# Later modulation rows of layer one: the bank turned in 32x32 blocks on VectorE, one product in place of four transpositions

## The chip, the cores and the metric

The kernel runs on one core of one Trainium2 chip. The metric is the device time of one execution in microseconds (us). The chip's engines work on their own instruction streams, each strictly in the order written, and meet only at semaphores: TensorE (PE in the profile; its weight loads are PEld), VectorE (DVE), ScalarE (ACT), GpSimd (POOL), and SyncE (SP), which issues the weight transfers.

## The reference, cut to what matters

Two trunk layers work on 256 context and 256 latent tokens of width 1024, in float32. Each layer has a mixer and a SwiGLU part, each behind a normalisation with a modulation: shifts, scales and gates that come from one vector for the latent tokens (`c`) and one for the context tokens (`c_ctx`). The change touches only how these modulation values are formed:

```python
sh1, sc1, g1, sh2, sc2, g2 = (m[:, None, :] for m in jnp.split(jax.nn.silu(c) @ mod_w[i] + mod_b[i], 6, axis=-1))
ch1, cs1, cg1, ch2, cs2, cg2 = jnp.split(jax.nn.silu(c_ctx) @ mod_w[i] + mod_b[i], 6, axis=-1)
hl = rms_norm(x, norm_mix[i]) * (1.0 + sc1) + sh1
hc = rms_norm(xc, norm_mix[i]) * (1.0 + cs1) + ch1
```

So per layer there are 6144 modulation values for each of two vectors. They come out of the products as rows (two rows, values along the free axis), and are needed as columns (value n on partition n mod 128), since the kernel keeps channels on partitions.

## The kernel before, in words

Everything is one program, written out by hand for each engine; the order of an engine's work is the order of its code, and the only thing that holds an instruction back is a semaphore wait in front of it. Weights stream from memory through a ring of three 1 MB slots; a slot is loaded again when TensorE has used it.

The modulation of the first layer is made in twelve pieces of 512 values. The first four stand at the start. The later eight (q = 0 to 7, called late) are spread over the layer's input projections, because their weights share the ring: each has two half products (`late_half`, numbers 2q and 2q+1). `LATE_AT` says behind which group of which stage each half stands: halves 0 to 5 in the six groups of the stage `xbc`, 6 in `small0`, 7 to 9 in `qk0`, 10 to 12 at the end of `v0`, 13 to 15 in `r0`.

One late piece goes through these steps:

- `late_half(2q)` and `late_half(2q+1)` on TensorE: four chunks of the contraction each write two rows into bank 4 of PSUM, at partitions 0, 32, 64 and 96. So the bank has four pairs of rows, the parts of the sum, and each part is 512 values long.
- `late_copy(q)` on ScalarE copies the bank to SBUF (`late_row`, 128 x 512, which is part of `wide_sb`).
- `late_columns(q)` on TensorE turns it with four full transpositions of 128 x 128 into bank 5. It is called at the head of the next even half, so a half product waits behind it in TensorE's stream; q = 4 and q = 7 have calls of their own, at the head of `ssd` and ahead of `gla`.
- `late_taken(q)` on VectorE adds the four parts (a reduction) and then the bias, into `mod`.

What stands around them on VectorE: in `xbc` it does the convolution of each of the twelve tiles (`taps`, one scaling and four multiply-adds of 128 x 512), then `evac`, a copy of an earlier tile's transposition, then what `besides` hangs on the tile's number; on tile 2 that is `token_sums`, four sums of 128 x 1024 for the products of a later stage. In the stages `qk0`, `v0` and `r0` it forms sums of weights as soon as a slot has landed (`added_weights`), and adds up outputs (`unit_added`).

The constant `pick` is 128 x 128; before, row t has its one at column t mod 32, and only its first two columns are used, by the first four pieces.

Of the kernel before, what the change touches and what calls it, by code (L numbers as in the profile page):

```python
# [7 lines left out]
P = 128  # L8
# [84 lines left out]
def constants():  # L93

    t = np.arange(P)[:, None]
    x = np.arange(P)[None, :]
    out = np.zeros((P, NCONST, P), np.float32)
    out[:, CI["ident"]] = t == x
    out[:, CI["ones"]] = 1
    out[:, CI["le"]] = t <= x  # L100
    out[:, CI["ge"]] = t >= x
    out[:, CI["gt"]] = t > x
    out[:, CI["lt"]] = t < x
    for b in range(LEV):
        same = (t >> b) == (x >> b)
        high = ((x >> b) & 1) == 1
        out[:, CI["lvl0"] + b] = same & np.where(high, t <= x, t > x)
        out[:, CI["lvl1"] + b] = same & np.where(high, t < x, t >= x)
    out[:, CI["lvl0"] + LEV] = t <= x
    out[:, CI["lvl1"] + LEV] = t >= x  # L110
    near = near_masks()
    for d in DIRS:
        out.reshape(P, -1)[:, CI[f"msk{d}"] * P:CI[f"msk{d}"] * P + NEAR * 32] = near[d]

    out[:, CI["pick"]] = (t % 32) == x
    return out


# [232 lines left out]
def backbone(nc, x_in, w_in, cols_in, rows_in, gate_in, const_in, out):  # L351
    plan = make_plan()
    ctx = ExitStack()
    with ctx:
# [27 lines left out]
        def cm(name, i=0):  # L382
            return const[:, CI[name] + i, :]
# [4 lines left out]
        def cl(name, i=0, n=1):  # L388
            return cols[:, COLS[name][0] + i:COLS[name][0] + i + n]
# [356 lines left out]
        def latent_tile(d, k):  # L746
# [17 lines left out]
            gla_qk gla_scores gla_taken gla_zeroed h_ready hidden k_tok k_tok1 k_tr k_tr1 l2_ln l2_mul l2_rs  # L764
            l2_sq l2_sum merged gated_last mix_rs mix_transposed mixed banks_zeroed mod_columns mod_copied mod_rows mod_taken mod1_used rows_copied rows_spread rs scaled
            square square_used ssd_bc ssd_diag ssd_dt ssd_exp ssd_masked ssd_p ssd_pair ssd_r ssd_seg ssd_summed ssd_x ssd_y
            dt_copied dt_turned late_rows late_copied late_columns late_taken summed neg_eg beta_lanes inv_zeroed z_done z_taken z_ready
            """.split()}

        conv_sems = {stage: {n: sem(f"{n}_{stage}") for n in "conv padded silu tr tr_taken".split()}  # L770
# [142 lines left out]
        def _(pe):  # L913
# [29 lines left out]

            def late_columns(q):

                pe.wait_ge(S["late_copied"], q + 1)
                if q > 0:
                    pe.wait_ge(S["late_taken"], q)
                for t in range(4):
                    last = nc.tensor.transpose(psum[:, 5, t * P:(t + 1) * P], late_row[:, t * P:(t + 1) * P], ident)  # L950
                last.then_inc(S["late_columns"], 1)

            def between(stage, g):

# [991 lines left out]
        def _(act):  # L1946
            link, own = in_order(act, steps["act"])

            def f(o, i, func, **kw):
                return nc.scalar.activation(o, i, func, **kw)  # L1950
# [8 lines left out]
                f(mod_row[:, q * 512:(q + 1) * 512], psum[:, b % 4, :], ACT.Copy).then_inc(s_drained[b % 4], 1)  # L1959
                act.wait_ge(s_drained[b % 4], b // 4 + 1)  # L1960

            def late_copy(q):
                act.wait_ge(S["late_rows"], q + 1)
                if q > 0:
                    act.wait_ge(S["late_columns"], q)
                own(f(late_row, psum[:, 4, :], ACT.Copy).then_inc(S["late_copied"], 1), S["late_copied"])

            def mod1_copy(q, bank):

                act.wait_ge(S["mod_rows"], q + 1)  # L1970
# [44 lines left out]
            def conv_stage(stage):  # L2015
# [46 lines left out]
                def besides(t):  # L2062
                    if stage == "qkv" and t == 4:
                        gdn_edges()
                    if stage == "qkv" and t in (17, 19, 21, 23):
                        l2_scales(t - 17)
                    if stage == "qkv" and 13 <= t < 29 and t % 2 == 1:
                        l2_squares(t // 2 - 6)
                    if stage == "xbc" and t in (3, 7, 11):
                        late_copy(t // 4)  # L2070

                for t in range(2 * first):
                    b = out_of(stage, t // 2, t % 2)
# [109 lines left out]
            def keys_and_queries():  # L2183
                first_copied("qk0", 0)
                for g in range(4):
                    unit_copied("qk0", g)
                    if g % 2 == 0:
                        late_copy(3 + g // 2)
                    if g == 0:
                        load_tables(LOG_EXP)  # L2190
                        act.wait_ge(S["dt_raw"], 1)
                        log1p_exp_neg_abs(tmp128, dt, S["dt_ln"])
                        act.dma_start(gate, gate_in).then_inc(s_gate, 16)

            def gla():
# [1 line left out]
                unit_copied("v0", 2)  # L2197
                gate_logs(3)
                unit_copied("v0", 3)
                late_copy(5)  # L2200
                mixed("ssd", 8, 0, lambda t: cl("ssd_norm", t), mixT, T)
                first_copied("r0", 0)
                for g in range(4):
                    unit_copied("r0", g)
                    if g % 2 == 0:
                        late_copy(6 + g // 2)

                def square_sums(p):

# [380 lines left out]
        def _(dve):  # L2590
# [3 lines left out]
            def tt(o, a, b, op):  # L2594
                return V.tensor_tensor(o, a, b, op)  # L2595
# [4 lines left out]
            def ts(o, a, s1, s2, op0, op1=None):  # L2600
                return V.tensor_scalar(o, a, s1, s2, op0, op1) if op1 else V.tensor_scalar(o, a, s1, None, op0)
# [4 lines left out]
            def bc(a, axis, n):  # L2606
                sh = list(a.shape)
                sh.insert(axis, n)
                return a.unsqueeze(axis).to_broadcast(sh)
# [13 lines left out]
            def four_rows(bank):  # L2623
                return psum[:, bank, :].rearrange("p (t c r) -> p t r c", c=4, r=32)[:, :, 0:2, :]

            def late_taken(q):
                at = 4 * (MOD_FIRST + q)
                dve.wait_ge(S["late_columns"], q + 1)
                m = mod[:, 0, at:at + 4]
                link(V.tensor_reduce(m, four_rows(5), AX_X, ALU.add))  # L2630
                own(tt(m, m, bc(cl("mod_b", at, 4), 2, 2), ALU.add).then_inc(S["late_taken"], 1), S["late_taken"])

            def mod1_taken(q):
                dve.wait_ge(S["mod_columns"], q + 2)
# [23 lines left out]
            def conv_stage(stage):  # L2658
# [37 lines left out]
                def besides(t):  # L2696
                    if t >= 2 and stage == "xbc":
                        evac(t - 2)
                    if stage == "qkv" and t in (4, 6):
                        added_weights("qkv", 2 + t // 2)  # L2700
                    if stage == "qkv" and t in KEYS_SCALED:
                        l2_scaled(KEYS_SCALED[t])
                    if stage == "qkv" and t == 6:
                        dve.wait_ge(S["edge"], 2)
                        own(ts(neg_eg, eg, -1.0, None, ALU.mult).then_inc(S["neg_eg"], 1), S["neg_eg"])
                    if stage == "xbc" and t in (6, 9):
                        late_taken(t // 9)
                    if stage == "xbc" and t == 2:
                        token_sums(HEAD_SIDES, "mix0", 0, 1)
# [122 lines left out]
            def gla():  # L2832
                def key_taken(h):
                    dve.wait_ge(S["k_tr"], h + 1)
                    own(copy(k_tok0[:, :, h * P:(h + 1) * P], psum[:, 6 + h % 2, :].rearrange("p (a b) -> p a b", a=TT)).then_inc(S["k_tok"], 1), S["k_tok"])
# [4 lines left out]
                gate_taken(3)  # L2840
                unit_added("v0", 3)
                added_weights("r0", 0)
                late_taken(5)
                key_taken(0)
                added_weights("r0", 1)
                unit_added("r0", 0)
                key_taken(1)
                added_weights("r0", 2)
                unit_added("r0", 1)
                late_taken(6)  # L2850
# [1 line left out]
                added_weights("r0", 3)  # L2852
                unit_added("r0", 2)
                key_taken(3)
                unit_added("r0", 3)
                late_taken(7)
                ffn_gain(0)
# [124 lines left out]
            def added_weights(stage, j):  # L2982

                block, a = unit_weights(stage, j)
                s1, s2, s3, s4 = (unit_sums(stage, j)[:, m, :].rearrange("p (c n) -> p c n", n=P) for m in range(4))
                dve.wait_ge(s_w[(block - FIRST) % RING], 16 * ((block - FIRST) // RING + 1))
                if j > SEVENS[stage][0] + 1:
                    dve.wait_ge(U["products"], PRODUCT["p4", stage, j - 2])
                link(tt(s1, a[:, 0, :, 1, :], a[:, 1, :, 1, :], ALU.add))
                link(tt(s2, s1, a[:, 0, :, 0, :], ALU.subtract))  # L2990
                tt(s3, a[:, 0, :, 0, :], a[:, 0, :, 1, :], ALU.subtract)
                tt(s4, a[:, 1, :, 0, :], s2, ALU.subtract).then_inc(U["sums"], 1)
                dve.wait_ge(U["sums"], unit_no(stage, j) + 1)
# [278 lines left out]
            def skips(heads):  # L3272
                for h in heads:
                    sl = slice(h * SSD_P, (h + 1) * SSD_P)
                    link(ts(y0[:, :, sl], x0[:, :, sl], row_bc[:, ROWV["dskip"] + h:ROWV["dskip"] + h + 1], None, ALU.mult))
# [2 lines left out]
            late_taken(2)  # L3278
            added_weights("qk0", 1)
            unit_added("qk0", 0)  # L3280
            dve.wait_ge(S["dt_turned"], 1)
            own(tt(dt, psum[:, 7, 0:128].rearrange("p (a b) -> p a b", a=TT), bc(row_bc[:, 0:32], 1, TT), ALU.add).then_inc(S["dt_raw"], 1), S["dt_raw"])
            added_weights("qk0", 2)
# [5 lines left out]
            added_weights("qk0", 3)  # L3289
            unit_added("qk0", 2)  # L3290
            late_taken(3)
            skips(range(8, SSD_H))
            unit_added("qk0", 3)
            ssd()
# [158 lines left out]
```

## Time and profile before

| what | value |
|---|---|
| median of 3 runs | 1893.02 us (1892.48 to 1896.28) |
| span of the profiled execution | 1896.1 us |
| time of the slowest run, 0.2 us over that span | 1896.28 us |
| TensorE busy | 1817.7 us (96%) |
| VectorE busy | 1151.5 us (61%) |
| ScalarE busy | 639.7 us (34%) |
| TensorE transpositions of the late pieces (line 950) | 32 |

The span runs from the first to the last instruction. The page does not say which of the three runs it was taken from; the slowest one is the nearest to the span, and is used here as the profiled execution's own time. A row of the timeline gives the start of an instruction or of a run of like ones, their length, the engine, the line of the kernel, the tiles written and read, the shapes and the count, and in brackets how long the engine was idle before it and what released it. A product in float32 appears as two MATMUL records (two passes), a transposition as one. In the names of a product the operand that streams stands first, then the one that is loaded as weights.

### The profile page before, as it was taken

How to read it: one execution, taken by the hardware profiler on the slowest of the kernel's cores; microseconds unless marked ns; L12 is line 12 of the kernel's file. 1: busy time of each engine (PE TensorE's matmuls, PEld its weight loads, DVE VectorE, ACT ScalarE, POOL GpSimd, SP SyncE). 2: the span in 40 equal slices, each digit the busy share in tenths (PEclk: the TensorE clock that was granted, in tenths of full speed). 3: DMA queues.
4: the chain of work that ended last, by engine and by line, in shares of the span. 5: the costliest groups of instructions: out<-in, count | busy, mean ns of one | idle time of the engine just before them, and what ended most of it. 6: DMA issues, size and time to landing. Idle time of an engine off the chain costs nothing. (4 is left out here: it accounts for less than half of the span.)

```text
span 1896.1 us, 35060 instructions
## 1 busy us (share of the span) xinstructions
PE 1817.7 (96%) x14372; PEld 1441.3 (76%) x14372; DVE 1151.5 (61%) x2295; ACT 639.7 (34%) x1474; POOL 127.8 (7%) x122
## 2 busy tenths in 40 slices
PE   6999999999998999999999999999989998999997
PEld 2447777886667868888888878887765666999997
DVE  2653676523788453345544377776858878866765
ACT  3221223633552021111100043675255787122210
POOL 0000232000000100000000000001211111000000
PEclk9999999998999999999999999999989999999999
DMA  7433201134311222222222232122235201345442
GB/s 302 177 117 136 90 23 45 67 134 156 135 47 35 93 85 70 86 89 90 89 85 91 75 107 94 67 77 81 90 104 183 74 5 66 134 136 176 156 167 101
DMA packets 28174, 195.99 MB, mean 103 GB/s; under 512 B 3020, under 2 KB 4301, under 8 KB 5870
## 3 DMA queue, kind: packets, MB, share of 16 engines
q1 hardware_dynamic: 27970, 193.61, 28.9%
q8 instruction: 114, 1.87, 0.4%
q14 instruction: 46, 0.38, 0.1%
q10 hardware_dynamic: 44, 0.14, 0.0%
HBM read 192.69 MB, written 1.05 MB: 102 GB/s over the span
## 5 line engine op out<-in xcount | busy, mean ns | idle before, releaser
L1950 ACT ACTIVATE ws_sb<-psum 128x256 f32<-128x256 f32 (+4 forms) x446 | 186.7, 420 | 856.8 <-PE psum L915 821.1
L915 PE MATMUL psum<-arena_sb,ws_sb 128*128 128x256 f32 (+3 forms) x2208 | 378.0, 324 | 3.0 <-ACT ws_sb L1950 1.3
L915 PEld LDWEIGHTS psum<-arena_sb,ws_sb 128*128 128x128 f32 (+1 forms) x2208 | 317.1, 183 | 42.8 <-issue 15.0
L915 PE MATMUL psum<-hT_sb,ring_sb 128*128 128x256 f32 (+3 forms) x1344 | 326.1, 390 | 2.0 <-ACT hT_sb L1950 1.1
L915 PEld LDWEIGHTS psum<-hT_sb,ring_sb 128*128 128x128 f32 (+1 forms) x1344 | 228.9, 189 | 80.3 <-issue 56.6
L2595 DVE TENSOR_TENSOR ws_sb<-ws_sb,psum 128x256 f32<-128x256 f32 (+2 forms) x310 | 121.3, 400 | 188.2 <-ACT ws_sb L1950 88.4
L915 PE MATMUL psum<-arena_sb,ring_sb 128*128 128x256 f32 (+1 forms) x1168 | 213.7, 333 | 3.0 <-ACT arena_sb L1950 1.7
L915 PEld LDWEIGHTS psum<-arena_sb,ring_sb 128*128 128x128 f32 x1168 | 183.4, 191 | 22.0 <-DVE ws_sb L2595 2.4
L2595 DVE TENSOR_TENSOR ws_sb<-ring_sb 128x512 f32<-128x512 f32 (+1 forms) x166 | 116.8, 704 | 120.3 <-PE psum L915 68.2
L915 PE MATMUL psum<-ring_sb,hT_sb 128*128 128x256 f32 (+4 forms) x1024 | 168.4, 347 | 0.1
L915 PEld LDWEIGHTS psum<-ring_sb,hT_sb 128*128 128x128 f32 (+1 forms) x1024 | 136.0, 174 | 36.7 <-issue 16.0
L2598 DVE SCALAR_TENSOR_TENSOR ws_sb<-ws_sb,cols_sb 128x512 f32<-128x512 f32 (+1 forms) x176 | 123.8, 703 | 19.4 <-ACT ws_sb L1950 13.5
L915 PE MATMUL psum<-arena_sb 128*32 128x32 f32 (+2 forms) x1552 | 108.8, 242 | 5.0 <-DVE arena_sb L2595 3.5
L915 PEld LDWEIGHTS psum<-arena_sb 128*32 128x32 f32 (+1 forms) x1552 | 96.0, 138 | 14.8 <-DVE arena_sb L2595 4.3
L3350 POOL TENSOR_TENSOR wide_sb<-wide_sb 128x512 f32<-128x512 f32 (+1 forms) x20 | 24.9, 1244 | 994.9 <-ACT wide_sb L1950 994.6
L915 PE MATMUL psum<-const_sb,arena_sb 64*128 64x256 f32 (+5 forms) x576 | 84.5, 392 | 5.7 <-ACT ws_sb L1950 2.0
L2595 DVE TENSOR_TENSOR arena_sb<-ws_sb 128x256 f32<-128x256 f32 (+1 forms) x84 | 30.1, 359 | 87.3 <-ACT ws_sb L1950 85.8
L915 PE MATMUL psum<-hT_sb,ws_sb 128*128 128x256 f32 (+1 forms) x416 | 81.1, 338 | 1.5 <-ACT ws_sb L1950 1.5
L915 PEld LDWEIGHTS psum<-const_sb,arena_sb 64*128 64x128 f32 (+3 forms) x576 | 45.7, 176 | 41.8 <-issue 26.3
L915 PEld LDWEIGHTS psum<-hT_sb,ws_sb 128*128 128x128 f32 x416 | 67.4, 191 | 8.7 <-ACT ws_sb L1950 2.5
L915 PE MATMUL psum<-ws_sb 128*32 128x32 f32 (+4 forms) x1872 | 65.9, 215 | 0.6 <-issue 0.6
L1950 ACT ACTIVATE arena_sb<-psum 128x512 f32<-128x512 f32 (+1 forms) x69 | 38.9, 563 | 80.5 <-PE psum L915 78.1
(217 smaller groups left out, 2279.2 us busy)
## 6 DMA issues: line engine op xcount, KB each, us to landing
ring_sb<-w SPq DMA_DIRECT2D x146, 1024.0 KB, 4.9
hT_sb<-w SPq DMA_DIRECT2D x16, 1024.0 KB, 5.0
arena_sb<-w SPq DMA_DIRECT2D x8, 1024.0 KB, 18.4
ring_sb<-w SPq DMA_DIRECT2D x8, 768.0 KB, 4.3
xT_sb<-x SPq DMA_DIRECT2D x2, 2048.0 KB, 9.6
const_sb<-consts SPq DMA_DIRECT2D x1, 2048.0 KB, 10.5
y<-xT_sb SPq DMA_DIRECT2D x1, 1024.0 KB, 4.8
ring_sb<-w SPq DMA_DIRECT2D x2, 256.0 KB, 4.0
```

Of the source, the lines that this page charges most:

```text
L915: return nc.tensor.matmul(o, l, r, start=start, stop=stop, **kw)
L1950: return nc.scalar.activation(o, i, func, **kw)
L2595: return V.tensor_tensor(o, a, b, op)
L2598: return V.scalar_tensor_tensor(out=o, in0=a, scalar=sc, in1=b, op0=op0, op1=op1)
L3350: G_.tensor_tensor(wide[:, 2, lo:T], wide[:, 2, lo:T], wide[:, c % 2, lo:T], ALU.add).then_inc(S["square_used"], 1)
```

## The change

The bank is no longer copied by ScalarE and transposed by TensorE. VectorE turns it straight from PSUM in blocks of 32 x 32 into `late_row` (`late_turned`): in each block the two rows become two columns. One ordinary product on TensorE then takes these 32 columns (two of each of the sixteen blocks) as the streaming operand and `pick` as weights. `pick` now has its ones wherever row and column agree modulo 32, so the product adds the four parts and leaves the sum on all four groups of 32 partitions. VectorE picks from each group what belongs there and adds the bias, in four additions on 32 partitions each that do not wait for each other, in place of a reduction and an addition.

`late_copy` goes from ScalarE with all its eight calls. The eight calls of `late_turned` are placed in VectorE's code by hand.

```diff
-    out[:, CI["pick"]] = (t % 32) == x
+    out[:, CI["pick"]] = (t % 32) == (x % 32)
...
             def late_columns(q):
 
-                pe.wait_ge(S["late_copied"], q + 1)
+                pe.wait_ge(S["late_turned"], q + 1)
                 if q > 0:
                     pe.wait_ge(S["late_taken"], q)
-                for t in range(4):
-                    last = nc.tensor.transpose(psum[:, 5, t * P:(t + 1) * P], late_row[:, t * P:(t + 1) * P], ident)
-                last.then_inc(S["late_columns"], 1)
+                mm(psum[:, 5, 0:32].rearrange("p (b r) -> p b r", r=2), cm("pick"),
+                   late_row.rearrange("p (b r) -> p b r", r=32)[:, :, 0:2]).then_inc(S["late_columns"], 1)
...
-            def late_copy(q):
-                act.wait_ge(S["late_rows"], q + 1)
-                if q > 0:
-                    act.wait_ge(S["late_columns"], q)
-                own(f(late_row, psum[:, 4, :], ACT.Copy).then_inc(S["late_copied"], 1), S["late_copied"])
...
-                    if stage == "xbc" and t in (3, 7, 11):
-                        late_copy(t // 4)
...
             def late_taken(q):
                 at = 4 * (MOD_FIRST + q)
                 dve.wait_ge(S["late_columns"], q + 1)
-                m = mod[:, 0, at:at + 4]
-                link(V.tensor_reduce(m, four_rows(5), AX_X, ALU.add))
-                own(tt(m, m, bc(cl("mod_b", at, 4), 2, 2), ALU.add).then_inc(S["late_taken"], 1), S["late_taken"])
+                parts = psum[:, 5, 0:32].rearrange("p (t u r) -> p t u r", u=4, r=2)
+                for u in range(4):
+                    rows_ = slice(32 * u, 32 * u + 32)
+                    ins = tt(mod[rows_, 0, at:at + 4], parts[rows_, :, u], bc(cl("mod_b", at, 4)[rows_], 2, 2), ALU.add)
+                own(ins.then_inc(S["late_taken"], 1), S["late_taken"])
+
+            def late_turned(q):
+
+                dve.wait_ge(S["late_rows"], q + 1)
+                if q > 0:
+                    dve.wait_ge(S["late_columns"], q)
+                own(V.transpose(late_row, psum[:, 4, :]).then_inc(S["late_turned"], 1), S["late_turned"])
...
+                    if stage == "xbc" and t in (3, 7, 11):
+                        late_turned(t // 4)
                     if stage == "xbc" and t in (6, 9):
                         late_taken(t // 9)
...
                 added_weights("r0", 0)
+                late_turned(5)
                 late_taken(5)
                 key_taken(0)
                 added_weights("r0", 1)
                 unit_added("r0", 0)
                 key_taken(1)
+                late_turned(6)
...
                 key_taken(3)
+                late_turned(7)
                 unit_added("r0", 3)
...
             unit_added("qk0", 0)
+            late_turned(3)
             dve.wait_ge(S["dt_turned"], 1)
...
             late_taken(3)
+            late_turned(4)
             skips(range(8, SSD_H))
```

VectorE in the stage `xbc`, before: the last of the four sums of `token_sums`, the convolution of tile 3, the copy of an earlier tile, and the start of tile 4.

```order
L2595 TENSOR_TENSOR xT_sb<-hT_sb,xT_sb 128x1024 [waits h_ready,dve_step]
L2601 TENSOR_SCALAR ws_sb<-ws_sb,cols_sb 128x512 [waits silu_xbc,bank_drained3,up_sides]
L2598 SCALAR_TENSOR_TENSOR ws_sb<-ws_sb,cols_sb 128x512 [waits dve_step] x4
L2604 COPY arena_sb<-psum 128x4x128 [waits tr_xbc,conv_xbc]
L2601 TENSOR_SCALAR ws_sb<-ws_sb,cols_sb 128x512 [waits silu_xbc,bank_drained0,tr_taken_xbc]
```

The same place of the changed kernel:

```order
L2581 TENSOR_TENSOR xT_sb<-hT_sb,xT_sb 128x1024 [waits h_ready,dve_step]
L2587 TENSOR_SCALAR ws_sb<-ws_sb,cols_sb 128x512 [waits silu_xbc,bank_drained3,up_sides]
L2584 SCALAR_TENSOR_TENSOR ws_sb<-ws_sb,cols_sb 128x512 [waits dve_step] x4
L2590 COPY arena_sb<-psum 128x4x128 [waits tr_xbc,conv_xbc]
L2626 STREAM_TRANSPOSE wide_sb<-psum 128x512 [waits late_rows,tr_taken_xbc]
L2587 TENSOR_SCALAR ws_sb<-ws_sb,cols_sb 128x512 [waits silu_xbc,bank_drained0,late_turned]
```

The first turn (q = 0) stands behind tile 3's copy, so behind everything of tiles 0 to 3 and the four sums.

TensorE at the first late piece, before: the first half of the third group's product, the four transpositions, the half product that waits behind them, and the rest of the group.

```order
L915 MATMUL psum<-hT_sb,ring_sb 128x512 [waits bank_drained0,weights_ready1]
L915 MATMUL psum<-hT_sb,ring_sb 128x512 x7
L950 MATMUL psum<-const_sb,wide_sb 128x128 [waits late_copied]
L950 MATMUL psum<-const_sb,wide_sb 128x128 x3
L915 MATMUL psum<-ring_sb,small_sb 2x512 [waits weights_ready2]
L915 MATMUL psum<-ring_sb,small_sb 2x512 x3
```

The same place of the changed kernel:

```order
L915 MATMUL psum<-hT_sb,ring_sb 128x512 [waits bank_drained0,weights_ready1]
L915 MATMUL psum<-hT_sb,ring_sb 128x512 x7
L915 MATMUL psum<-wide_sb,const_sb 128x32 [waits late_turned]
L915 MATMUL psum<-ring_sb,small_sb 2x512 [waits weights_ready2]
L915 MATMUL psum<-ring_sb,small_sb 2x512 x3
```

One product stands in place of four transpositions, at the same place; its wait is now for VectorE.

VectorE at the start of `r0` in the changed kernel: the sums of the first weights, the turn of q = 5, its taking, and the copy of the first keys.

```order
L2581 TENSOR_TENSOR ws_sb<-ring_sb 128x512 [waits weights_ready2,up_adds]
L2581 TENSOR_TENSOR ws_sb<-ws_sb,ring_sb 128x512 [waits dve_step]
L2581 TENSOR_TENSOR ws_sb<-ring_sb,ws_sb 128x512
L2626 STREAM_TRANSPOSE wide_sb<-psum 128x512 [waits late_columns,late_rows,up_sums]
L2581 TENSOR_TENSOR mod_sb<-psum,cols_sb 32x8 [waits late_columns,late_turned]
L2581 TENSOR_TENSOR mod_sb<-psum,cols_sb 32x8 x3
L2590 COPY extra_sb<-psum 128x4x128 [waits k_tr,late_taken]
```

Before, the bank of q = 5 was copied by ScalarE, which did not wait for these weights; now the turn stands behind the sums, whose first waits for a transfer (`weights_ready2`).

## Rows read from the trace of the kernel before

**Rows 1.** Busy time by stretch (start:end, length, busy by engine, clock, DMA).

```profile
55.00:146.00 91.00, 91.00 (x307) 41.88 (x307) 58.21 (x84) 17.86 (x33) 0.00 (x0) 1.00 0.43 159
...
397.00:458.00 61.00, 58.71 (x512) 53.96 (x512) 19.79 (x40) 15.18 (x34) 0.00 (x0) 1.00 0.38 136
```

**Rows 2.** Timeline of TensorE, 40 to 205 us.

```profile
78.83 0.60 PE L950 MATMUL psum<-const_sb,wide_sb 128*128 128x128 f32 x4
79.36 1.04 PE L915 MATMUL psum<-ring_sb,small_sb 128*2 128x512 f32 x8
...
110.82 0.60 PE L950 MATMUL psum<-const_sb,wide_sb 128*128 128x128 f32 x4
...
201.44 0.60 PE L950 MATMUL psum<-const_sb,wide_sb 128*128 128x128 f32 x4
201.88 1.28 PE L915 MATMUL psum<-small_sb,const_sb 128*128 128x64 f32 x10
203.00 1.95 PE L915 MATMUL psum<-arena_sb 128*128 128x128 f32 x16
```

**Rows 3.** Timeline of VectorE, 40 to 205 us.

```profile
72.52 1.23 DVE L2595 TENSOR_TENSOR xT_sb<-hT_sb 128x1024 f32<-128x1024 f32 x1
...
76.30 1.23 DVE L2595 TENSOR_TENSOR xT_sb<-hT_sb,xT_sb 128x1024 f32<-128x1024 f32 x1
...
81.29 0.69 DVE L2604 COPY arena_sb<-psum 128x512 f32<-128x512 f32 x1
...
104.51 0.19 DVE L2630 TENSOR_REDUCE mod_sb<-psum 128x8 f32<-128x32 f32 x1
104.73 0.17 DVE L2595 TENSOR_TENSOR mod_sb<-mod_sb,cols_sb 128x8 f32<-128x8 f32 x1
...
108.67 0.69 DVE L2604 COPY arena_sb<-psum 128x512 f32<-128x512 f32 x1
```

**Rows 4.** Timeline of ScalarE, 60 to 205 us: the copy of q = 0.

```profile
72.66 0.60 ACT L1950 ACTIVATE wide_sb<-psum 128x512 f32<-128x512 f32 x1
```

**Rows 5.** Groups by form on VectorE: block transpositions (busy us, mean ns, idle before).

```profile
L3166 DVE STREAM_TRANSPOSE ws_sb<-ws_sb 128x1024 f32<-128x1024 f32 x2 | 3.9, 1971 | 0.0
...
L3322 DVE STREAM_TRANSPOSE small_sb<-small_sb 128x128 f32<-128x128 f32 x1 | 0.3, 311 | 0.4 <-ACT small_sb L1950 0.4
```

**Rows 6.** Timeline of TensorE, 396 to 401 us: the transpositions of q = 5.

```profile
398.37 0.66 PE L950 MATMUL psum<-const_sb,wide_sb 128*128 128x128 f32 x4 [0.84 <-ACT arena_sb L1950]
398.96 1.04 PE L915 MATMUL psum<-ring_sb,small_sb 128*2 128x512 f32 x8
```

**Rows 7.** Timeline of VectorE, 396 to 401 us: first and last of four weight sums.

```profile
397.10 0.69 DVE L2595 TENSOR_TENSOR ws_sb<-ring_sb 128x512 f32<-128x512 f32 x1 [6.90 <-DMA ring_sb<-w]
...
399.16 0.68 DVE L2595 TENSOR_TENSOR ws_sb<-ring_sb,ws_sb 128x512 f32<-128x512 f32 x1
```

**Rows 8.** Timeline of all engines, 456 to 461 us: q = 7.

```profile
457.21 0.19 DVE L2630 TENSOR_REDUCE mod_sb<-psum 128x8 f32<-128x32 f32 x1
...
457.99 0.48 DVE L2913 MEMSET psum<- 128x512 f32 x1 [0.18 <-DVE gain_sb L2598]
...
458.62 1.02 PE L915 MATMUL psum<-const_sb,arena_sb 64*128 64x448 f32 x4 [1.54 <-DVE psum L2913]
```

**Rows 9.** Timeline of TensorE, 342 to 349 us.

```profile
347.94 1.41 PE L915 MATMUL psum<-ws_sb,xT_sb 128*128 128x128 f32 x5 [2.64 <-ACT ws_sb L1950]
```

**Rows 10.** Timeline of TensorE, 1312 to 1317 us.

```profile
1315.30 1.07 PE L915 MATMUL psum<-wide_sb,const_sb 128*32 128x256 f32 x16 [2.33 <-POOL wide_sb L3337]
```

**Rows 11.** Busy time by stretch, TensorE alone (start:end, length, busy, clock, DMA).

```profile
347.84:351.10 3.26, 3.15 (x15) 0.50 0.02 5
...
1392.40:1402.20 9.80, 9.80 (x284) 0.50 0.02 5
```

**Rows 12.** Who TensorE waited for (us in total, times, longest).

```profile
PE psum L915 <- DVE ws_sb L3166: 5.3, 1, 5.3
...
PE psum L915 <- DMA ring_sb<-w: 0.8, 2, 0.4
```

More of the change, by code:

```diff
@@ L766, in backbone @@
             square square_used ssd_bc ssd_diag ssd_dt ssd_exp ssd_masked ssd_p ssd_pair ssd_r ssd_seg ssd_summed ssd_x ssd_y
-            dt_copied dt_turned late_rows late_copied late_columns late_taken summed neg_eg beta_lanes inv_zeroed z_done z_taken z_ready
+            dt_copied dt_turned late_rows late_turned late_columns late_taken summed neg_eg beta_lanes inv_zeroed z_done z_taken z_ready
             """.split()}
@@ L2186, in keys_and_queries @@
                     unit_copied("qk0", g)
-                    if g % 2 == 0:
-                        late_copy(3 + g // 2)
                     if g == 0:
@@ L2199, in gla @@
                 unit_copied("v0", 3)
-                late_copy(5)
                 mixed("ssd", 8, 0, lambda t: cl("ssd_norm", t), mixT, T)
@@ L2204, in gla @@
                     unit_copied("r0", g)
-                    if g % 2 == 0:
-                        late_copy(6 + g // 2)
                 def square_sums(p):
```

## The prediction

> **What bounds the kernel now.** I read the busy times by stretch first, then the timelines of TensorE, VectorE and ScalarE around each late piece, then the groups of transpositions, and last TensorE's waits and its clock. In the stage `xbc`, from 55 to 146 us, TensorE is busy in all 91.00 of 91.00 us, at the full clock (1.00, its level of 2.4 GHz), and VectorE in 58.21 [rows 1]. From 397 to 458 us TensorE is busy in 58.71 of 61.00 us [rows 1]. So the late pieces lie where TensorE sets the time: a microsecond taken out of its stream is gained, and one that it must wait there is lost, unless a later wait of its own gives it back. The reader is to see in [rows 2] that the four transpositions of a piece run back to back with the products around them: 78.83 to 79.36 us, no idle time in brackets. ScalarE had copied the bank long before, at 72.66 us [rows 4]. The question for each of the eight pieces is therefore what the product costs, and whether VectorE has turned the bank when TensorE comes to it.
>
> **The product.** It removes four passes that take 79.36 - 78.83 = 0.53 us [rows 2]; the other places look alike, from 0.44 us (201.44 to 201.88, the least) [rows 2]. It adds two passes with 32 streamed columns and 128 x 128 weights. The nearest row is a run of ten short passes, most of them 64 columns wide, with such weights: 201.88 to 203.00 us, 0.112 us each [rows 2]. Two are 0.22 us; I take 0.23. A piece at which nothing is late thus gains 0.3 us. Bounds: no gain, if 32 columns cost what four transpositions do, and 0.4 us, if most of the weight load is hidden.
>
> By the Trainium skill ("Perfetto Trace Analysis", section Transposes) a logical transposition should be done as a transposition and not as a standard matmul, which speaks against this product. The row of ten passes speaks for it here, because a standard pass costs 0.112 us and a transposing one 0.53 / 4 = 0.13, and the product has half as many; with the rule taken as no gain at all, the sum below would be 2.0 us higher (0.3 at seven places, less rounding).
>
> **The turn.** VectorE shows block transpositions of 128 x 128 in 0.311 us and of 128 x 1024, with reordered rows, in 1.971 us [rows 5]. Between the two lies 0.311 + 384 x (1.971 - 0.311) / 896 = 1.02 us for 512 columns; a plain copy of 128 x 512 out of PSUM takes 0.69 us [rows 3]. The turn here reads and writes without reordering, like the 0.311 us row, which costs no more than its width suggests, so I take 0.72 us and keep 0.69 to 1.02.
>
> The Trainium skill ("Vector Engine (DVE) Microarchitecture Reference", section 3.8) says that the block transposition is pipelined to one element per cycle and lane, which at the 0.96 GHz of "VectorE: DVE Perf Modes" gives an estimate of 0.53 us plus a fixed part. The row of 128 x 1024 takes nearly twice as long for each element; by the rule the sum stands as it is, by that row it is 0.6 us higher (0.3 at each of two places).
>
> **Where VectorE stands at each piece.** At q = 0 it is late. The four sums of `token_sums` run from 72.52 to 76.30 + 1.23 = 77.53 us, then comes tile 3, then the copy at 81.29 us, which ends at 81.98 [rows 3]; only then the turn, which ends at 82.0 + 0.72 = 82.7 us. TensorE asks at 78.83 [rows 2]. It goes on at 82.7, needs 0.1 us to see it and start cold, and 0.25 us for the product, so the half product behind it starts at 83.1 in place of 79.36: **+3.8 us**. Nothing else of TensorE's stream stands ahead of the wait, and the half product, the rest of the group and all later groups are queued behind it.
>
> At q = 1 the copy starts at 108.67 and ends at 109.36 us [rows 3]; the taking of q = 0 ahead of it grows by some 0.2 us, so the turn ends at 110.3. TensorE asks at 110.82 [rows 2]; the product fits, but its weight load can hardly be pulled ahead: **-0.2 us**, or 0 with the longer turn.
>
> At q = 2, 3, 4 and 6 the turn comes ahead of, or in, a stretch in which VectorE stands idle, and TensorE asks later: **-1.2 us** for the four (0.3 each). At q = 3 the turn waits for the half product of its own piece and holds up the addition behind it; only ScalarE waits for that, and it has lost its own copy at that spot.
>
> At q = 5 VectorE is late again. Its four sums of weights start with a landed transfer, at 397.10, and end at 399.16 + 0.68 = 399.84 us [rows 7]; the turn ends at 400.6. TensorE asks at 398.37 us, after 0.84 us of idle time for ScalarE, and started the half product at 398.96 [rows 6]. Now it starts at 400.6 + 0.1 + 0.3 = 401.0: **+2.0 us**. The transfer was released by an earlier product and does not move.
>
> At q = 7 TensorE waits 1.54 us anyway for VectorE's clearing of a bank, at 457.99 us, behind the taking, which starts at 457.21 [rows 8]. So the cheaper product gains nothing. The taking is four additions on 32 partitions in place of a reduction and an addition that waits for it, 0.19 and 0.17 us [rows 3]. Chained, four would be 0.8 us, fully overlapped about as long as the two now: **+0.2 us**, bounds 0 and 0.4.
>
> ScalarE's eight copies of 0.60 us [rows 4] are worth nothing: at q = 5 they stand ahead of copies that TensorE waits for, but there TensorE will wait longer for VectorE.
>
> **The clock.** TensorE waits 82.8 - 78.9 = 3.9 us at q = 0, and at q = 5, with the 0.84 us ahead of it, some 3.1 us. After a wait of 2.64 us [rows 9] the granted clock was 0.50 (1.2 GHz) from 347.84 to 351.10 us, with TensorE busy [rows 11]; after one of 2.33 us [rows 10] no lower clock is to be seen. 3.26 us at half the clock cost 1.6 us. I take that twice: **+3.2 us**. Bounds: nothing, if the clock holds, and 4.9 us each, as after the wait of 5.3 us [rows 12], where 9.80 us ran at half the clock [rows 11].
>
> **Sum.** 3.8 - 0.2 - 1.2 + 2.0 + 0.2 + 3.2 = 7.8 us. On the profiled execution's 1896.28 us that is 1904.1. That execution is 3.26 us above the median of the three runs; on the median of 1893.02 us it is **1900.8 us**, 0.41% slower.
>
> **The rivals.**
> *The clock holds* at both places: 4.6 us, 1897.6 us. For it speaks the wait of 2.33 us without a fall; against it that both new waits are longer than the 2.64 us that sufficed. If it falls at one place, 6.2 us, 1899.2.
> *The clock stays low longer*, as after the 5.3 us wait: up to 4.6 + 9.8 = 14.4 us, 1907.4. Against it: there the work that followed was hundreds of tiny passes, while behind both new waits stand dense products, as at 347.94 us.
> *The delay is made good* (not slower): TensorE loses the 5.8 us at the two stalls, but a later wait of its own that hangs on nothing it does shrinks by as much, and what is left is -0.2 - 1.2 + 0.2 = -1.2 us, 1891.8. It decides from such a wait of more than 5.8 us on. The only such waits after 83 us are those for the ring's transfers, 0.8 us in all [rows 12], and these are released by TensorE itself. I find none.
> *The change does not do what it says on TensorE*: the product of 32 columns costs what four transpositions do, so the products at both stalls cost 0.3 more and the gains of 0.2 and 1.2 fall away: 7.8 + 0.6 + 1.4 = 9.8 us, 1902.8. Against it stand the ten short passes of [rows 2].
>
> **How the numbers follow.** Forecast, both stalls with the clock falling at one or both: 0.62, of which the likeliest has it at both. The clock holds: 0.14. Lower clock for longer: 0.08. No gain on TensorE: 0.06. Delay partly or wholly made good: 0.10, of which 0.03 ends more than 0.2% faster, where one of the long stretches of low clock of [rows 11] (4.9 us) goes as well. A measurement of this kernel can tell 0.2%, 3.8 us, from no change. The case of a holding clock lies near that bound (4.6 us), so a third of it counts as the same: same 0.07 + 0.05 = 0.12, faster 0.03, slower 0.85. The range takes in the holding clock, less a microsecond for the spread of the runs, and the longer turn with one long stretch of low clock: 1896.5 to 1905.0.
>
> **What would show it.** Right, if the profile after shows TensorE idle for 3.5 to 4.5 us ahead of the first product of 32 columns, released by VectorE's turn; 2 to 2.5 us more at q = 5; no idle time at the other six; a turn of 0.7 to 1.0 us; half products that start 0.22 to 0.25 us behind their product; and a clock of 0.50 for some 3 us behind both stalls. Wrong, if the turn of q = 0 comes ahead of the four sums or TensorE does not wait at it, or if the time to the end of `xbc` grows but the end of the program does not move.

## The result, and the profile after

The changed kernel takes 1904.19 us (median of 4 runs, 1903.50 to 1906.10) where the kernel before takes 1893.24 us (4 runs): a ratio of 1.0054, with a 95% interval of 1.0042 to 1.0067. It is slower by 10.95 us. The prediction was 7.8 us slower, with a range from 3.5 to 12.0 us.

The page of the profile after gives the busy time of each engine:

```profile
span 1901.7 us, 35044 instructions
...
PE 1816.6 (96%) x14356; PEld 1439.7 (76%) x14356; DVE 1159.5 (61%) x2319; ACT 635.5 (33%) x1466; POOL 127.4 (7%) x122
```

TensorE is busy for 1.1 us less than before (1817.7), and the span is longer by 5.6 us. So TensorE stands idle for 6.7 us more. The list of whom TensorE waited for (total, times, longest, in us) has a line that the list of before does not have:

```profile
PE psum L915 <- DVE wide_sb L2626: 8.3, 2, 4.5
```

Line 2626 is the turn on VectorE. Two of the eight pieces wait for it, and no other does. TensorE's timeline after shows which two; it answers to [rows 2, 6, 8]:

```profile
82.91 0.64 PE L915 MATMUL psum<-wide_sb,const_sb 128*128 128x32 f32 x2 [3.79 <-DVE wide_sb L2626]
83.47 1.88 PE L915 MATMUL psum<-ring_sb,small_sb 128*2 128x512 f32 x8
...
117.20 0.30 PE L915 MATMUL psum<-wide_sb,const_sb 128*128 128x32 f32 x2
117.43 1.04 PE L915 MATMUL psum<-ring_sb,small_sb 128*2 128x512 f32 x8
...
405.08 0.61 PE L915 MATMUL psum<-wide_sb,const_sb 128*128 128x32 f32 x2 [4.51 <-DVE wide_sb L2626]
405.61 1.88 PE L915 MATMUL psum<-ring_sb,small_sb 128*2 128x512 f32 x8
...
467.69 1.02 PE L915 MATMUL psum<-const_sb,arena_sb 64*128 64x448 f32 x4 [2.13 <-DVE psum L2913]
```

At q = 0 the half product starts at 83.47 us, 4.1 us later than in [rows 2]; 0.1 of that was there before the wait (the group ahead starts at 72.09 us, before at 71.96), so the stall is worth 4.0. At q = 1 there is no wait, and the half product follows its product by 0.23 us in place of 0.53. At q = 5 it starts at 405.61 us against 398.96 in [rows 6]. The same half product takes 1.04 us at q = 1 and 1.88 us behind both stalls: there the clock is low, as the view by stretch below shows. VectorE's timeline after tells why the turns are late; it answers to [rows 3, 7, 8]:

```profile
76.42 1.23 DVE L2581 TENSOR_TENSOR xT_sb<-hT_sb,xT_sb 128x1024 f32<-128x1024 f32 x1
...
78.27 3.11 DVE L2584 SCALAR_TENSOR_TENSOR ws_sb<-ws_sb,cols_sb 128x512 f32<-128x512 f32 x4
81.41 0.69 DVE L2590 COPY arena_sb<-psum 128x512 f32<-128x512 f32 x1
82.14 0.72 DVE L2626 STREAM_TRANSPOSE wide_sb<-psum 128x512 f32<-128x512 f32 x1
...
401.32 0.69 DVE L2581 TENSOR_TENSOR ws_sb<-ring_sb 128x512 f32<-128x512 f32 x1 [8.03 <-DMA ring_sb<-w]
...
403.39 0.68 DVE L2581 TENSOR_TENSOR ws_sb<-ring_sb,ws_sb 128x512 f32<-128x512 f32 x1
404.11 0.72 DVE L2626 STREAM_TRANSPOSE wide_sb<-psum 128x512 f32<-128x512 f32 x1
...
465.99 0.69 DVE L2581 TENSOR_TENSOR mod_sb<-psum,cols_sb 32x8 f32<-32x8 f32 x4
```

At neither place does the turn wait for its own data. At q = 0 it works through the last of the four sums of `token_sums`, the convolution of tile 3 and a copy, and only then comes to the turn. At q = 5 the turn stands behind four sums of weights, and before these VectorE sat idle for 8.03 us, waiting for a transfer that the turn does not need.

The view of busy time by stretch (start:end, length, busy of TensorE, granted clock, DMA share, GB/s), in stretches of a microsecond at the edges, shows the clock:

```profile
81.00:82.00 1.00, 0.00 (x0) 0.68 0.91 385
...
83.00:88.00 5.00, 5.00 (x13) 0.50 0.01 3
...
88.00:89.00 1.00, 1.00 (x4) 0.91 0.00 0
...
402.00:403.00 1.00, 0.00 (x0) 0.60 0.20 82
403.00:408.00 5.00, 2.92 (x13) 0.50 0.02 5
...
409.00:410.00 1.00, 1.00 (x10) 0.98 0.67 221
```

The clock falls to 0.50 (1.2 GHz) while TensorE still waits. A mean of 0.68 from 81 to 82 us stands for (1 - 0.68) / 0.5 = 0.64 us at the lower level, so it falls at 81.36; a mean of 0.91 from 88 to 89 stands for 0.18 us, so it is back at 2.4 GHz at 88.18: 6.8 us at the lower level. At q = 5 the same reckoning gives 402.2 to 409.04 us, 6.8 us again.

The two profiled executions lie only 5.6 us apart, the medians 10.95. Every run whose span is listed takes 1.7 to 1.9 us more than its span (1903.50 for 1901.7 here), so the span of 1896.1 us before stands for some 1897.9 us, and not for the 1896.28 us of the table ahead: that execution lies 4.7 us above its median, this one 0.7 under its own. The forecast was made on the median and does not change. The two profiles differ also in stretches of low clock away from the two stalls. The profile of before has one behind the 2.64 us wait of [rows 9, 11], and one more behind q = 7:

```profile
460.00:471.00 11.00, 9.90 (x123) 0.53 0.52 221
```

In the profile after, the same wait of 2.64 us is there (TensorE goes on at 352.54 us), and the clock stays up behind it, as it does behind q = 7:

```profile
352.50:355.50 3.00, 2.96 (x26) 1.00 0.03 8
460.00:480.00 20.00, 14.65 (x183) 1.00 0.40 161
```

So the medians are the measure here, and the timelines are read place by place.

### The profile page after: what moved, and what is told of

Same layout as the page of the kernel before. It is cut to its first block and busy times, and to the rows that moved or that the text cites. A ratio compares the mean times of both kernels' runs of the same rounds, so it can differ in the third digit from the quotient of the medians.

```text
span 1901.7 us, 35044 instructions
## 1 busy us (share of the span) xinstructions
PE 1816.6 (96%) x14356; PEld 1439.7 (76%) x14356; DVE 1159.5 (61%) x2319; ACT 635.5 (33%) x1466; POOL 127.4 (7%) x122
## 3 DMA queue, kind: packets, MB, share of 16 engines
HBM read 192.69 MB, written 1.05 MB: 102 GB/s over the span
## 5 line engine op out<-in xcount | busy, mean ns | idle before, releaser
L2584 DVE SCALAR_TENSOR_TENSOR ws_sb<-ws_sb,cols_sb 128x512 f32<-128x512 f32 (+1 forms) x176 | 123.8, 703 | 19.5 <-ACT ws_sb L1949 13.5
L915 PE MATMUL psum<-wide_sb,const_sb 128*32 128x256 f32 (+3 forms) x360 | 61.7, 436 | 15.0 <-DVE wide_sb L2626 8.3
```

Of the source, the lines that this page charges most:

```text
L915: return nc.tensor.matmul(o, l, r, start=start, stop=stop, **kw)
L2584: return V.scalar_tensor_tensor(out=o, in0=a, scalar=sc, in1=b, op0=op0, op1=op1)
```

## The experiments

In what follows "over before" is the median less that of the kernel before, measured beside it: 1893.36 us (35 runs) for the first four kernels, 1892.27 us (16 runs) for the last three. An interval of a ratio is 0.001 to 0.002 wide to either side, or 2 to 4 us, so a difference of two such numbers is good to some 3 us. The mean granted clock of a run is its mean over the whole span; one of 0.99 says that TensorE lost at most 0.01 of the span to the lower level.

**The theory**: VectorE's place in its own order at q = 0 and q = 5 makes TensorE wait, and the low clock behind each wait adds to that. **The rivals**: the new instructions are themselves dearer (the product, the turn, the four additions); or the two stalls cost only their length; or one of them is made good later.

### The turn of q = 0 ahead of the sums and the convolution that hold it up

```diff
+                    if stage == "xbc" and t == 2:
+                        late_turned(0)
                     if t >= 2 and stage == "xbc":
                         evac(t - 2)
...
-                    if stage == "xbc" and t in (3, 7, 11):
+                    if stage == "xbc" and t in (7, 11):
                         late_turned(t // 4)
```

> The changed kernel with the first turn (q = 0) moved ahead of the side sums, to VectorE's tile 2, ahead of the copy of tile 0; nothing else differs. Theory (VectorE's place in its own stream makes TensorE wait): the idle time of 3.79 us ahead of the first product of 32 columns goes, with it the stretch of low clock from 81 to 89 us (2.3 us by the shift of the timelines), and the piece gains 0.3 us: 1904.2 - 6.4 = about 1897.8 us, 1.0024 of before. Rival (the wait is there, but is made good later in the program): the same time as the changed kernel, 1904 us, with the 3.79 us gone from this place. Rival (the stall alone counts, the clock does not): 1900 us.

Measured: 1898.51 us (12 runs), ratio 1.0026 (1.0016 to 1.0037), 5.15 us over before. TensorE's timeline has no wait at q = 0 and the old one at q = 5:

```profile
77.82 0.30 PE L915 MATMUL psum<-wide_sb,const_sb 128*128 128x32 f32 x2
...
396.40 0.61 PE L915 MATMUL psum<-wide_sb,const_sb 128*128 128x32 f32 x2 [3.42 <-DVE wide_sb L2626]
```

Of the loss of 10.95 us, 5.8 go with this one line of VectorE's order. The stall of 4.0 us and the 0.3 that an unhindered piece gains are 4.3 of it; the rest, 1.5 us, is smaller than the intervals. Of the clock, little came back: the mean granted clock of these runs is 0.9876, against 0.9872 in the four runs of the changed kernel and 0.9867 in six more (the last experiment). In this profile it was low behind q = 7, where the profile after had 1.00; what decides that is not shown:

```profile
459.70:473.20 13.50, 12.04 (x130) 0.50 0.46 196
```

### The turn of q = 5 ahead of the sums of weights

```diff
-                added_weights("r0", 0)
                 late_turned(5)
+                added_weights("r0", 0)
```

> The changed kernel with the turn of q = 5 ahead of the sums of the first weights of r0; nothing else differs. Theory: TensorE's idle time of 4.51 us ahead of the product of q = 5 falls back to the 0.8 us that it waited before, and the low clock behind it (402 to 410 us) goes: 3.6 + 1.6 to 2.0 + 0.3 = about 5.6 us, 1898.6 us, 1.0028 of before. Rival (the transfer of the first r0 weights, not the turn, sets the time there): TensorE waits at the sums a little later instead, and the time stays at 1904 us.

Measured: 1898.09 us (12 runs), ratio 1.0026 (1.0016 to 1.0036), 4.73 us over before. Here TensorE waits at q = 0 as in the changed kernel, and at q = 5 only for ScalarE, as before the change [rows 6]:

```profile
82.01 0.64 PE L915 MATMUL psum<-wide_sb,const_sb 128*128 128x32 f32 x2 [3.79 <-DVE wide_sb L2626]
...
403.07 0.41 PE L915 MATMUL psum<-wide_sb,const_sb 128*128 128x32 f32 x2 [0.84 <-ACT arena_sb L1949]
```

This stall is worth 6.2 us. The mean granted clock is 0.9898.

### Both turns early

The two edits together.

> Both moves at once. Theory (the two stalls are the whole loss, and the product is cheaper): seven pieces gain 0.2 to 0.3 us each, the taking ahead of gla costs 0.3: 1.5 us faster than before, 1891.7 us, ratio 0.999. Rival (the turn or the four additions on VectorE cost something of their own): 1893 to 1896 us, above 1.000.

Measured: 1890.86 us (12 runs), ratio 0.9986 (0.9976 to 0.9996), 2.50 us under before. It beats both kernels. On TensorE both waits for the turn are gone:

```profile
79.22 0.30 PE L915 MATMUL psum<-wide_sb,const_sb 128*128 128x32 f32 x2
79.46 1.04 PE L915 MATMUL psum<-ring_sb,small_sb 128*2 128x512 f32 x8
...
395.29 0.41 PE L915 MATMUL psum<-wide_sb,const_sb 128*128 128x32 f32 x2 [0.84 <-ACT arena_sb L1949]
395.63 1.04 PE L915 MATMUL psum<-ring_sb,small_sb 128*2 128x512 f32 x8
```

VectorE does the turn of q = 5 in time that it used to sit idle, ahead of the transfer:

```profile
388.60 0.72 DVE L2626 STREAM_TRANSPOSE wide_sb<-psum 128x512 f32<-128x512 f32 x1 [1.42 <-PE psum L915]
394.17 0.69 DVE L2581 TENSOR_TENSOR ws_sb<-ring_sb 128x512 f32<-128x512 f32 x1 [4.85 <-DMA ring_sb<-w]
```

The clock holds where the changed kernel lost it (ten microseconds behind each place):

```profile
79.00:89.00 10.00, 10.00 (x37) 1.00 0.45 179
394.00:404.00 10.00, 9.16 (x80) 1.00 0.48 185
```

The two places add up: 5.8 + 6.2 = 12.0 us singly, 10.95 + 2.50 = 13.5 us together, the same within the intervals. Nothing of either stall is made good later. And the new instructions are not dearer: with all of them in place and no stall, the kernel is faster than before.

### TensorE kept busy during the stalls

Four unused products of 128 x 512 stand ahead of the wait, in the two late pieces that stall (q = 0 and 5). The turns stay late.

```diff
             def late_columns(q):
 
+                if q in (0, 5):
+                    for _ in range(4):
+                        mm(psum[:, 5, :], ones, cms("ident", 4).rearrange("p a b -> p (a b)"))
                 pe.wait_ge(S["late_turned"], q + 1)
```

> The changed kernel with four products of 128 x 512 into the free bank 5 ahead of TensorE's wait at q = 0 and at q = 5; they compute nothing that is used, and fit into the waits (4 x 0.86 us = 3.4 us). Theory (the stalls cost their length and a stretch of low clock behind them): both stalls stay in length, TensorE idle under 1 us at each, the granted clock stays at 1.00 behind both: 2.3 + 1.6 to 2.0 us less than the changed kernel, about 1900 us, 1.0037 of before. Rival (the low clock is no part of the loss): 1904 us.

Measured: 1898.40 us (12 runs), ratio 1.0024 (1.0014 to 1.0035), 5.04 us over before. TensorE's timeline shows the filled waits, and behind them the half product at full speed, 1.04 us in place of 1.88:

```profile
77.80 3.60 PE L915 MATMUL psum<-const_sb 128*128 128x512 f32 x8
81.75 0.41 PE L915 MATMUL psum<-wide_sb,const_sb 128*128 128x32 f32 x2 [0.36 <-DVE wide_sb L2629]
82.08 1.04 PE L915 MATMUL psum<-ring_sb,small_sb 128*2 128x512 f32 x8
...
399.09 3.70 PE L915 MATMUL psum<-const_sb 128*128 128x512 f32 x8 [0.84 <-ACT arena_sb L1952]
402.63 0.30 PE L915 MATMUL psum<-wide_sb,const_sb 128*128 128x32 f32 x2
```

```profile
80.00:90.00 10.00, 9.64 (x30) 1.00 0.18 74
400.00:410.00 10.00, 10.00 (x72) 1.00 0.33 109
```

The useful work is held up as long as in the changed kernel, and yet 10.95 - 5.04 = 5.9 us come back, with products that compute nothing that is used. That is the clock's part. The mean granted clock of all runs says the same: 0.9907 in these twelve, as in the 35 of before, and 0.9908 with both turns early, against 0.9872 and 0.9867 in the changed kernel. A difference of 0.0037 in 1900 us is 7 us, the most that the clock can have cost; part of the low stretch lay in the waits themselves. What is left against both turns early, 5.04 + 2.50 = 7.5 us, is the part of the stalls' length.

### Half as many products

The same edit with two products in place of four.

> The changed kernel with two products of 128 x 512 that nobody uses, in place of four, ahead of TensorE's wait at q = 0 and q = 5: the idle time left is about 2.1 us at q = 0 and, behind 0.84 us of idle time and the two products, 1.4 to 2.5 us at q = 5. The stalls stay as long. Theory (a wait must be some 2.6 us or more to bring the clock down, as in the rows of before): the clock stays at 1.00 at both places and the time is that of the kernel with four products, about 1898.5 us, 1.0025 of before. Rival (any wait of 2 us in a dense stretch brings it down): the clock falls at one or both, 1901 to 1904 us.

Measured: 1898.89 us (10 runs), ratio 1.0029 (1.0017 to 1.0042), 6.62 us over before. Some of the wait is left idle at both places, and the clock holds:

```profile
80.83 0.41 PE L915 MATMUL psum<-wide_sb,const_sb 128*128 128x32 f32 x2 [2.08 <-DVE wide_sb L2629]
...
401.58 0.41 PE L915 MATMUL psum<-wide_sb,const_sb 128*128 128x32 f32 x2 [1.15 <-DVE wide_sb L2629]
```

```profile
80.00:90.00 10.00, 9.17 (x35) 1.00 0.08 34
400.00:410.00 10.00, 8.85 (x75) 1.00 0.31 107
```

Two do as well as four, within the intervals. The condition in the expectation, that a wait must be some 2.6 us long to bring the clock down, does not hold: in this same profile the clock was 0.50 for 6.8 us (from 461.7 us on) behind q = 7, where TensorE had waited 2.13 us.

### The kernel before, with the wait alone

Nothing of the change is in this kernel. TensorE, ahead of the old transpositions of q = 0, waits until VectorE has made the copy behind which the changed kernel puts its turn.

```diff
             def late_columns(q):
 
                 pe.wait_ge(S["late_copied"], q + 1)
+                if q == 0:
+                    pe.wait_ge(conv_sems["xbc"]["tr_taken"], 2)
```

> The kernel before, with its copies on ScalarE and its four transpositions, and one wait added: at q = 0 TensorE waits until VectorE has done the copy (evac) of tile 1, the step behind which the changed kernel's turn stands. No work is added, left out or moved. Theory (where VectorE stands is the loss, not the turn or the product): TensorE idle for 3.0 to 3.1 us at q = 0 (the stall of 3.79 us less the turn of 0.72), low clock behind it, 3.1 + 2.3 to 2.9 = 5.4 to 6.0 us: about 1899 us, 1.003 of before. Rival (the new instructions are the loss): under 1 us, 1894 us.

Measured: 1900.64 us (7 runs), ratio 1.0039 (1.0025 to 1.0054), 8.37 us over before.

```profile
80.99 0.63 PE L952 MATMUL psum<-const_sb,wide_sb 128*128 128x128 f32 x4 [3.13 <-DVE arena_sb L2606]
```

```profile
80.00:90.00 10.00, 9.01 (x33) 1.00 0.16 66
```

The wait by itself makes the kernel slower, without one new instruction: that the loss at q = 0 is one of VectorE's order is shown. How it divides is shown only in part. The wait is 3.13 us long, and in the execution that was profiled, the fastest of the seven (1897.64 us), the clock held behind it. Over all seven the mean granted clock is 0.9887, against 0.9904 in the 16 runs of before: 0.0017 of 1896 us, so at most some 3.2 us for the clock. With the wait that makes up to 6.3 of the 8.37 us, and the remainder is within the intervals; so is the distance to the 5.8 us that the first experiment puts on this place. Where in the program the clock was low in the other six is not shown.

### The changed kernel once more

No edit, for a second profile of it.

> The changed kernel as it is, for more runs beside the others on one chip. Every theory here: 1904 us, 1.0054 of before, with waits of 3.8 us at q = 0 and 3.4 to 4.5 us at q = 5 (the transfer ahead of the turn may land a microsecond sooner or later) and a low clock behind each.

Measured: 1903.33 us (6 runs), ratio 1.0057 (1.0038 to 1.0075), 11.06 us over before. TensorE's wait at q = 5 is shorter here, and VectorE's timeline says why:

```profile
402.27 0.61 PE L915 MATMUL psum<-wide_sb,const_sb 128*128 128x32 f32 x2 [3.40 <-DVE wide_sb L2626]
402.81 1.88 PE L915 MATMUL psum<-ring_sb,small_sb 128*2 128x512 f32 x8
```

```profile
398.51 0.69 DVE L2581 TENSOR_TENSOR ws_sb<-ring_sb 128x512 f32<-128x512 f32 x1 [6.92 <-DMA ring_sb<-w]
...
401.30 0.72 DVE L2626 STREAM_TRANSPOSE wide_sb<-psum 128x512 f32<-128x512 f32 x1
```

The transfer came 1.1 us sooner for VectorE (6.92 us of waiting against 8.03), and TensorE's wait is shorter by the same 1.1 us: VectorE's weight sums, and with them the transfer, set the stall at q = 5. Behind both stalls the clock was at 0.50 for 6.8 us again. It also fell behind q = 7, where the profile after had 1.00, behind the same wait of 2.13 us:

```profile
465.50:472.30 6.80, 6.04 (x14) 0.50 0.94 402
```

## Why the prediction was right, and where it missed

The sign, the two places and their cause were as the prediction had them. Two terms of the sum were too small.

| term | predicted, us | measured, us |
|---|---|---|
| q = 0, stall | +3.8 | +4.0 |
| q = 1 | -0.2 | -0.3 |
| q = 2, 3, 4 and 6, each | -0.3 | -0.2 to -0.3 |
| q = 5, stall | +2.0 | +2.5 and +3.6 in two profiles |
| q = 7 | +0.2 | +0.3 |
| low clock | +3.2 | +4.6 and +5.3 in two profiles, +5.9 by medians |
| sum | +7.8 | +10.95 (medians) |

From the traces, the measured terms come to 10.0 to 11.1 us; some 0.6 of that is counted in two of them, since each stall's product runs slowly in the low clock, so 9.4 to 10.5 in all.

**The product** was foreseen at 0.23 us; at q = 1, 3 and 6 it is 0.23 to 0.24 (117.20 to 117.43 us) in place of 0.53, at q = 2 0.34 in place of 0.58. The rival that it is no cheaper has fallen: on TensorE, one product of 32 columns costs less than half of four transpositions here. The Trainium skill ("Perfetto Trace Analysis", section Transposes) wants a transposition done as one and not as a standard matmul. The trace does not speak against that, since the transposition went to VectorE, and the product only picks and adds.

**The turn** was foreseen at 0.72 us; the view by form, of VectorE after, gives 0.716 for all eight:

```profile
L2626 DVE STREAM_TRANSPOSE wide_sb<-psum 128x512 f32<-128x512 f32 x8 | 5.7, 716 | 1.8 <-PE psum L915 1.6
L2581 DVE TENSOR_TENSOR mod_sb<-psum,cols_sb 32x8 f32<-32x8 f32 x32 | 5.2, 162 | 1.5 <-PE psum L915 1.0
```

From 128 columns (read from SBUF) to 512 (read from PSUM) it grows by (716 - 311) / 384 = 1.05 ns for a column, and the row with reordered elements in [rows 5] was no guide. By the Trainium skill ("Vector Engine (DVE) Microarchitecture Reference", section 3.8) the block transposition keeps up one element per cycle and lane; with the 0.96 GHz of the Trainium skill's page "VectorE: DVE Perf Modes" (section Specifications) that gives an estimate of 1.04 ns, and the trace agrees.

**q = 0.** The turn ends at 82.86 us where 82.7 was foreseen, and TensorE starts 0.05 us later. The miss of 0.2 us is the product's: at half the clock the half product follows it by 0.56 us, not 0.25.

**q = 5, the first step that was too small.** The prediction allowed 0.4 us from the end of the turn to the half product. In both profiles it is 0.8 us (405.61 - 404.83, 402.81 - 402.02), since the product starts 0.25 us behind the turn and runs at half the clock. That makes +2.5 us, as in the second profile (402.81 less the 398.87 at which TensorE asked is 3.94 us, against 398.96 - 397.53 = 1.43 before). In the first profile 1.1 us more come from the sentence that "the transfer was released by an earlier product and does not move". It moves from execution to execution, and a turn that is queued behind it moves along.

**The clock, the second.** "I take that twice" took the 3.26 us of [rows 11] as the price behind each stall. It was 6.8 us behind each. Of these TensorE was at work for 88.18 - 82.91 = 5.3 us and 409.04 - 405.08 = 4.0 us, and half of 9.3 is 4.6 us (in the second profile 5.5 and 5.2 us, so 5.3); by the kernel that keeps TensorE busy it is 5.9. The row was that of a shorter wait (2.64 us against 3.79 and 4.51), but the length of the wait alone does not settle the stretch, as q = 7 shows. The long case of [rows 11] was put at 0.08 and argued away, because other work stood behind that wait; what came lies between the two.

**q = 7.** The four additions take 0.69 us (465.99 us), where a reduction and an addition took some 0.4 [rows 3, 8]. TensorE's wait grows from 1.54 to 2.13 us, of which the cheaper product takes 0.3 back. The ends that the prediction gave, 0 and 0.4, hold for this delay; a low clock behind q = 7 it left out.

**The rivals.** A holding clock has fallen at both places. So has the delay that is made good: undone one at a time, the stalls give back 5.8 and 6.2 us, and together 13.5.

**What stays open.** Whether the clock falls behind a wait of 2.64 us or less differs from profile to profile, at q = 7 even between the two of the changed kernel, and no run here shows what decides it. At q = 7 the change lengthens the wait from 1.54 to 2.13 us; whether that costs anything in clock is open, as is the clock's share of each stall taken singly. In the profile after, the group of products ahead of q = 6 also took 0.4 us more (428.10 to 437.57 us, against 419.84 to 428.91 before), where with both turns early it took 8.93 us, none more; what held it up is not shown.

## What to carry to other kernels

A hand-off that moves to another engine inherits that engine's queue. Before it moves, read where the new engine stands in its own order at the moment when the waiting engine asks, and put the step right behind the last thing that it needs, ahead of work that waits for something else; here that is two lines in VectorE's code, and it turns a loss of 0.54% (0.42 to 0.67) into a gain of 0.14% (0.04 to 0.24). In a stage where TensorE is always busy, price a stall as its length plus half of the time that TensorE works at the low clock behind it, and take that time from a stall of about the same length ahead of the same kind of work; a shorter one did not give it here.

## What the runs showed of the hardware

- Around waits of 3.40 to 4.51 us in this dense work, the clock was 0.50 for 6.8 us each time, from the last microseconds of the wait into the work behind it, at all six places seen (two in each profile of the changed kernel, one in each with a single turn early). Behind 3.13 us in the bare wait, and 2.08 and 1.15 us with two unused products, it held.
- Shorter waits are not safe. Behind the 2.64 us of [rows 9] the clock fell in five of the nine profiles, behind the 2.33 us of [rows 10], where the kernel before had held it, in three (both turns early, four unused products, the bare wait), and behind q = 7 (1.54 or 2.13 us) in seven.
- Products that nobody uses, in a wait that cannot be avoided, were worth more than the idle time: 5.9 us for eight of them, good to some 3 us.
- Four additions of 32 x 8, each on its own 32 partitions and with no wait between them, take 0.69 us together, 162 ns each. That is about what one addition of 128 x 8 takes (0.17 us, [rows 3]): VectorE runs them one behind the other, and the split over partitions costs the full count.
